# Gate pairs on the queue of ScalarE, a reordered step from U to V, and 13 adds of the late tile in 12 V tiles

**Trace summary.** How to read it: one execution, slowest core, us unless ns; L and a number is a source line. 1 busy time by engine, 2 the same in 40 slices (tenths; PEclk the granted TensorE clock), 3 DMA queues, 4 the chain that set the end, 5 groups by cost and what they waited for, 6 DMA issues and landing times. The chain is left out here.

```text
span 4872.1 us, 67145 instructions
## 1 busy us (share of the span) xinstructions
PE 4554.3 (93%) x26277; PEld 3637.5 (75%) x26277; DVE 3635.2 (75%) x5490; ACT 1494.8 (31%) x1945; POOL 1570.4 (32%) x1387
## 2 busy tenths in 40 slices
PE   8999999999878888999998999999999958899998
PEld 8999999999755557997897555555555536677776
DVE  7767877777756665334567879798789877888987
ACT  4335555555422223223452000000000004344443
POOL 0000000000244440000011222356655546788860
PEclk9999999999878897999999999999999979999999
DMA  6643334333499995326567999999999999999995
GB/s 220 196 139 117 117 117 121 118 117 116 140 337 349 348 342 214 109 106 215 186 241 282 418 421 417 400 395 386 401 405 402 402 402 350 410 408 409 407 411 214
DMA packets 365747, 1376.64 MB, mean 283 GB/s; under 512 B 87572, under 2 KB 135204, under 8 KB 253944
## 3 DMA queue, kind: packets, MB, share of 16 engines
q0 software_dynamic: 138128, 725.54, 37.2%
q1 hardware_dynamic: 196616, 614.86, 35.2%
q10 hardware_dynamic: 30688, 31.96, 2.0%
HBM read 1277.05 MB, written 111.36 MB: 285 GB/s over the span
## 5 line engine op out<-in xcount | busy, mean ns | idle before, releaser
L2670 PE MATMUL i_ps<-f_xT,i_ut 128*128 128x384 f32 x4096 | 1325.0, 487 | 54.5 <-DMA i_ut<-in_u_tiles 53.9
L2670 PEld LDWEIGHTS i_ps<-f_xT,i_ut 128*128 128x128 f32 x4096 | 779.1, 190 | 598.4 <-issue 57.3
L441 PE MATMUL a_acc<-a_xo,a_wh 128*128 128x288 f32 x5904 | 1193.7, 297 | 25.4 <-DVE a_wl L780 13.5
L441 PEld LDWEIGHTS a_acc<-a_xo,a_wh 128*128 128x128 f32 x5904 | 946.0, 188 | 40.8 <-issue 20.4
L441 PE MATMUL a_acc<-a_xo,a_wl 128*128 128x288 f32 x2952 | 869.1, 294 | 0.0
L780 DVE TENSOR_TENSOR a_wl<-a_w,a_wh 128x1024 fp32r<-128x1024 f32 x363 | 444.8, 1225 | 195.7 <-ACT a_wh L590 173.8
L3092 POOL DMA_INDIRECT i_row<-in_expert_v,f_ei x320 | 482.8, 1509 | 232.2 <-DVE i_sum L2918 86.0
L441 PEld LDWEIGHTS a_acc<-a_xo,a_wl 128*128 128x128 f32 x2952 | 556.7, 189 | 0.0
L2918 DVE SCALAR_TENSOR_TENSOR i_ps<-i_row,i_cf,i_ps 128x2048 f32<-128x2048 f32 x190 | 447.5, 2355 | 130.1 <-DMA i_row<-in_expert_v,f_ei 120.3
L590 ACT CAST a_wh<-a_w 128x1024 fp32r<-128x1024 f32 x363 | 379.6, 1048 | 417.4 <-PE a_acc L441 369.7
L2909 DVE CUSTOM_DVE_ANT_0 i_row<-i_row,i_ps 128x2048 f32<-128x2048 f32 x192 | 430.2, 2285 | 75.1 <-DMA i_row<-in_expert_u,f_ei 73.0
(11 more groups left out here) (404 smaller groups left out, 6831.1 us busy)
## 6 DMA issues: line engine op xcount, KB each, us to landing
i_ut<-in_u_tiles SPq DMA_DIRECT2D x128, 1024.0 KB, 9.5
i_ut<-in_expert_v SPq DMA_DIRECT2D x128, 1024.0 KB, 12.9
a_w<-in_w_in SPq DMA_DIRECT2D x210, 512.0 KB, 4.0
f_w<-in_w_out SPq DMA_DIRECT2D x32, 1024.0 KB, 5.1
f_w<-in_w_query SPq DMA_DIRECT2D x32, 1024.0 KB, 5.2
tmp_Ha<-i_ho ACTq DMA_DIRECT2D x128, 192.0 KB, 9.2
tmp_uT<-a_out POOLq DMA_DIRECT2D x62, 288.0 KB, 4.0
tmp_Wd<-in_zeros SPq DMA_DIRECT2D x16, 1024.0 KB, 9.1
```

The costliest lines, as they stand in the source:

```text
L441: made = nc.tensor.matmul(bank(b), weights, x[:, k, :], start=(first and k == 0 and t == 0), stop=(last and k == HALF_K - 1 and t == 2), s ...
L2670: last = nc.tensor.matmul(p_h[:, e % 2, 0:ND], ut[:, e % RU, k * P:(k + 1) * P], xT[:, k, :], start=(k == 0), stop=(k == KT - 1))
```

**Starting point.**

- median of 3 runs: 4875.83 us (4872.77 to 4880.73)
- profiled execution, own time: 4873.94 us
- its span: 4872.1 us
- granted TensorE clock, mean: 0.963
- PE busy: 4554.3 us (93%)
- DVE busy: 3635.2 us (75%)
- ACT busy: 1494.8 us (31%)
- POOL busy: 1570.4 us (32%)
- DMA: 1376.64 MB, mean 283 GB/s
- U part ends, V part starts (first V matmul): 4046.4 us, 4058.8 us
- last V matmul ends: 4847.5 us

**Task.**

```python
def peer(x, w_query, sub_keys, expert_u, expert_v):
    ...
    def block(xb):                       # 128 tokens
        ...
        experts = jnp.take_along_axis(cand_i, best_j, axis=-1)     # (tokens, 8 heads, 16)
        gates = jax.nn.softmax(best_s, axis=-1).astype(xb.dtype)
        act = jax.nn.gelu(jnp.einsum('thkd,td->thk', expert_u[experts], xb), approximate=False)
        return jnp.einsum('thk,thkd->td', gates * act, expert_v[experts])
...
xp = layer_norm(DEEPNORM_ALPHA * xp + peer(xp, *peer_w), ln2_g[i], ln2_b[i])
```

**Change tried.**

- The loads of the gate pairs move from SyncE's queue to ScalarE's. SyncE no longer waits for the scatters ahead of U tile 122; ScalarE does, between evictions 121 and 122, and loads pairs 0 and 1 there. Pair n + 3 is loaded in V tile 2n + 1, behind v_hi.
- At the step, gate_hi(0) comes before eviction 127, gate_mul(0), gate_mul(1) and gate_lo(0) come among the last adds of tile 4, and v_lo(0) stands ahead of finish(4).
- GpSimd gathers the late tile's first eight V rows before it waits for the stored dots and takes the first sixteen picks.
- The late tile's adds go at 13/12 a V tile instead of 9/8; finish, squares, root and norm go from V tiles 120 to 126 to tiles 125 to 127.

```diff
-        adds_by = lambda e: 0 if e < 6 else min(PICKS, (e - 5) * 9 // 8)
-        gelu_at = [5] + [4 + 16 * u * 8 // 9 for u in range(1, 8)]
+        adds_by = lambda e: 0 if e < 6 else min(PICKS, (e - 5) * 13 // 12)
+        gelu_at = [5] + [4 + 16 * u * 12 // 13 for u in range(1, 8)]
@@ SyncE
-                def gate_tiles(n):
-                    if n >= 2:
-                        sp.wait_ge(gl_out, n - 1)
-                    sp.dma_start(hb[:, n % 2, :, :], dr["Ha"][n, :, :, 0:NV]).then_inc(hw_in[n % 2], 16)
-                    sp.dma_start(wb[:, n % 2, :, :], dr["Wd"][n]).then_inc(hw_in[n % 2], 16)
...
-                        if e == NE - 6:
-                            sp.wait_ge(routed, 4)
-                            sp.wait_ge(placed, 16 * 2 * PICKS)
-                            for m in range(4):
-                                sp.wait_ge(h_stored[m], 16)
-                            gate_tiles(0)
-                            gate_tiles(1)
...
-                sp.wait_ge(hi_out, 1)
-                sp.dma_start(qt[0:TS, :, :].rearrange("p a b -> p (a b)"), x1[TS:P, 1, :]).then_inc(hi_in, 16)
-                for m in range(4):
-                    sp.wait_ge(h_stored[m], 16 * (NE // 4))
-                gate_tiles(2)
                 for e in range(4, NE):
                     load_v(e)
-                    if e % 2 == 1 and e // 2 + 1 < NG:
-                        gate_tiles(e // 2 + 1)
+                    if e == 4:
+                        sp.wait_ge(hi_out, 1)
+                        sp.dma_start(qt[0:TS, :, :].rearrange("p a b -> p (a b)"), x1[TS:P, 1, :]).then_inc(hi_in, 16)
@@ ScalarE
+                def gate_tiles(n):
+                    if n >= 2:
+                        act.wait_ge(gl_out, n - 1)
+                    for e in (2 * n, 2 * n + 1):
+                        act.wait_ge(h_stored[e % 4], 16 * (e // 4) + 16)
+                    act.dma_start(hb[:, n % 2, :, :], dr["Ha"][n, :, :, 0:NV]).then_inc(hw_in[n % 2], 16)
+                    act.dma_start(wb[:, n % 2, :, :], dr["Wd"][n]).then_inc(hw_in[n % 2], 16)
...
                     for e in range(8):
+                        if r == 15 and e == 2:
+                            act.wait_ge(routed, 4)
+                            act.wait_ge(placed, 16 * 2 * PICKS)
+                            gate_tiles(0)
+                            gate_tiles(1)
                         if r == 15 and e == 5:
                             gate_gelu(0)
                             gate_gelu(1)
+                        if r == 15 and e == 7:
+                            gate_hi(0)
                         evict(8 * r + e)
-                gate_hi(0)
                 act.wait_ge(e_done, NE + 4)
-                for m in range(4):
-                    act.wait_ge(h_stored[m], 16 * (NE // 4))
                 v_hi(0)
+                gate_tiles(2)
                 for e in range(NE):
                     n = e // 2
                     if e + 1 < NE:
                         v_hi(e + 1)
+                    if e % 2 == 1 and n + 3 < NG:
+                        gate_tiles(n + 3)
...
-                    if e == 121:
+                    if e == 125:
                         square(LATE)
-                    if e == 123:
+                    if e == 126:
                         root(LATE)
@@ VectorE
                     for k in range(8):
+                        if c == 47 and k == 5:
+                            gate_mul(0)
+                            gate_mul(1)
+                        if c == 47 and k == 7:
+                            gate_lo(0)
                         add(4, 8 * (c - 40) + k)
                     hooks(c)
-                gate_mul(0)
-                gate_mul(1)
+                v_lo(0)
                 finish(4)
-                v_lo(0)
-                gate_lo(0)
+                for m in range(4):
+                    dve.wait_ge(h_stored[m], 16 * (NE // 4))
...
-                    if e == 120:
+                    if e == 125:
                         finish(LATE)
-                    if e == 122:
+                    if e == 126:
                         variance(LATE)
-                    if e in (124, 125, 126):
-                        norm(LATE, e - 124)
+                    if e == 127:
+                        for part in range(3):
+                            norm(LATE, part)
@@ GpSimd
                 pool.wait_ge(routed, 4)
+                for k in range(R):
+                    gather(first_v[LATE] + k, io["expert_v"], ei[:, LATE, k:k + 1])
                 for m in range(4):
                     pool.wait_ge(h_stored[m], 16 * (NE // 4))
                 for k in range(UN):
                     pick(k)
-                for k in range(R):
-                    gather(first_v[LATE] + k, io["expert_v"], ei[:, LATE, k:k + 1])
```

**Effect.** The kernel needs nearly the same time, 0.31% more.

The changed kernel takes 4892.45 us (median of 20 runs, 4880.48 to 4907.05) against 4878.59 us for the kernel before (20 runs on the same chips): ratio 1.0031, 95% interval 1.0023 to 1.0038. It is 0.31% slower, about 15 us, where 20 us less were forecast. The profiled execution has a span of 4883.7 us (before 4872.1).

What follows compares the result with a forecast made beforehand. The prediction took the DMA engines, not TensorE, to bound the kernel where the change acts. Its terms, -12 us at the step, -11 at the end and +3 for the cost, gave -20 us: 4856 us, between 4836 and 4871.

Steps and rivals of the forecast that it cites:

- I give it nothing: V part: the gate pairs' own queue shortens ScalarE's waits, VectorE waits for gathered rows instead; no gain counted.
- The step from U to V: Between U and V: the late tile's first eight gathers come first and fill 13 us of idle DMA time; -12 us.
- the V start: Start of V, behind tile 4's adds: expected within a few us of 4058.82, as gathers keep the DMA engines full.
- The stall of the last U tiles: TensorE's 53.86 us before the last U tiles, from SyncE holding loads back for the scatters: goes or shrinks.
- The pace and the tail: End of V: 13/12 adds a tile put the last gathers about four V tiles later, filling idle DMA time; -11 us.
- a crowded end: Last V tiles: finish and squares meet in tile 125, the norm in the last can delay v_hi and finish; +3 us.
- the 52 idle us at the end: Last 92 us: DMA share 0.57 idle, some 18 us of it behind the last matmul, some 11 of the rest fillable.
- The rival named for the slower side: V: ScalarE's ordered waits delay start and end, a third queue takes gathers' bandwidth; about 4888 us, chance of slower 0.08.

**Why the prediction missed.**

**The step that failed: "I give it nothing".** The prediction put the gate pairs' new queue down as neutral, since the DMA engines were full (share 1.02, 409 GB/s) and ScalarE's waits for the pairs would only turn into VectorE's waits for rows. It cost about 31 us (25 to 37 by the intervals of the two ratios, an estimate), and that is the main cause of the outcome. With the pairs' loads alone put back on SyncE's queue the kernel took 4866.42 us, 0.9967 of the time before, against 1.0031 with them on ScalarE's. With the old pace in both, the queue made 23 us (1.0025 against 0.9977).

What was overlooked is that only a pair's arrival has a deadline. A pair (256 packets of 1 KB and 128 of 2 KB by the layout of Ha and Wd) is issued when the buffers come free and needed two V tiles later, 12 us. On its own queue its second half landed 14.5 us after issue, 15.3 before, so ScalarE's waits were not shortened (114.9 us, before 111.6, over 4160 to 4780 us); the V tiles, which were hardly ever waited for, came in 8.9 us instead of 13.4. So the new queue gave bandwidth to those who had slack. With the V tiles ahead, little was left to load when a pair came late. Full DMA engines were also taken for a law. They stay full only while someone issues: in one such stall a late pair held gelu, v_lo and the adds, all three queues ran out of work, and the rate fell to 145 GB/s for 4 us. Over 4160 to 4720 us 11 stretches of 2 us fell under 300 GB/s, in six places; in the kernel before, and with the pairs on SyncE's queue, none did, although its pairs landed no sooner (15.8 us from issue to the last signal, against 15.1). At 409 GB/s what was not moved in those stretches is 13 us (an estimate) of the 19 us by which V tiles 8 to 120 took longer (698.3 against 679.4). Over 4160 to 4780 us the rate was 396 GB/s instead of 409, and the granted clock 0.96 instead of 0.98 with the pairs on SyncE's queue.

Two parts of the cost are told apart. ScalarE issued a pair 0.66 us (median) after its buffers were free, SyncE 0.03 us; issued a tile earlier by ScalarE, the kernel took 1.0011 of the time before, so some 10 us may be that, but the two intervals overlap. The rest hangs on packet size on a third queue: with the same bytes all in 2 KB packets (one half read from the wrong array) it was gone, 0.9944, level with 0.9955 for such packets on SyncE's queue; on SyncE's queue the same edit brought 6 us only. That the size alone does it, and not the array read from, is not shown. In the mixture a pair went through in a burst (390 of its about 412 packets in 4 us, beside 96 and 85 of the other queues) and then waited for a few stragglers: the 24th of its 32 landing signals came 8.5 us after issue, the last 15.1 us (medians). In 2 KB packets it got as many packets as the others (197, 210 and 249 in 8 us), and the two were 14.0 and 15.0 us. The explanation tried first, one turn for each packet between the larger ones of the other queues, fits the second and not the first, and it had the pair landing in about 10 us. Why the mixture comes in a burst with stragglers stays open.

The Trainium skill says in DMA: Bandwidth & Descriptors, section Issuing engines are not separate DMA queues, that transfers started by several engines share the same 16 DMA engines and that spreading them saves only the time of issuing. The traces agree that a third queue brings no bandwidth, 396 GB/s with three queues and 409 with two; here it even cost some. Its section Queues, rings and completion order has an engine go round the queues packet by packet, a packet being several descriptors. The even counts of the 2 KB run look like such turns; the 390 packets beside 96 and 85 would need turns of about four of the profile's packets, and no run here shows which.

**The step from U to V: right in size.** It was to bring 12 us by late gathers that fill idle DMA time, with the V start within a few us. With the step alone changed the kernel took 0.9977 of the time before, 11 us less (6.6 us of them at the start of the last V tile's v_lo in one profile each), and its DMA share from 4040 to 4060 us was 1.01 instead of 0.58. The first V matmul came 4.9 us after the start of tile 4's last add instead of 11.5; from one profile each, the start itself is within a few us of where it was. The stall of the last U tiles shrank from 53.86 to 26.25 us in the changed kernel, and tile 4's adds, behind which V starts, ended no sooner for it, as said.

**The pace and the tail: the mechanism holds, the size is not resolved.** 11 us were expected from later gathers, less 3 for a crowded end. With the pairs on SyncE's queue the new pace with its tail measured 5 us (0.9967 against 0.9977), with intervals that overlap, so neither the 8 us nor a gain at all is shown by the times. In the traces it is 15 us less over tiles 8 to 120 (679.4 against 694.5) and about 7 us back at the end: ScalarE's squares wait 4.9 us for finish in the same V tile 125, so that tile 127 starts 4.5 us late (10.1 us behind tile 126 instead of 5.6), and what follows the last v_lo takes 33.6 us instead of 30.7. Between the starts of tiles 8 and 120 both kernels moved nearly the same bytes (276.59 and 277.26 MB), at 407 and 399 GB/s: with the old pace the last row was gathered at 4755 us and the rate fell to 320 GB/s over 4760 to 4780 us, with the new one it stayed at 415. So the gain is idle DMA time behind the last gather that was filled, as the prediction had it; 15 us instead of 11, and 7 back instead of 3. (The last V matmul of the kernel before ended at 4850.26 us, not at 4847.5, so of the 52 idle us at the end 16 and not 18 lay behind it; nothing hangs on that.) On ScalarE's queue it was lost: 1.0031 with the new pace, 1.0025 with the old.

**The rival named for the slower side**, 4888 us, was close in time (4892.45) by luck. It had ScalarE's waits for the scatters and for finish as causes, which the runs put at no loss (the step as a whole gained) and about 5 us, and a third queue that takes bandwidth from gathers. The gathers were not slowed: 11.5 us to landing before, 11.2 after. The queue hurt through the gate pairs themselves. Put right, the sum is -11 for the step, -5 for the pace and +31 for the queue: +15 us. The three terms are differences of measured ratios in one order, so they add up by themselves; taken in the other order they are -11, +23 for the queue at the old pace and +3 for the pace on ScalarE's queue.

**What to carry to other kernels.**

Before a load moves to a queue of its own, ask which loads have a deadline and which have slack: a second or third queue shares the same DMA engines, and it may well speed up the loads that nobody waits for. When DMA engines are full, look for the one small transfer whose buffer loop is only two deep, and at the last part of it to land. Here moving such a load, with not a byte more, cost 31 us, and the DMA share hardly showed it (1.00 against 1.02); the rate in stretches of 2 us did. And where one edit has several parts, price each alone: here a gain of 11 us, and perhaps one of 5, hid behind a loss of 31.

**What the hardware showed that was not expected.**

- 256 KiB + 256 KiB in 1 KB and 2 KB packets on a third queue ran in a burst, 390 packets in 4 us beside 96 and 85, with stragglers up to 10 us behind; in 2 KB packets alone they got 197 in 8 us, as many as each of the busy queues, and landed together. Between the two kernels lay 42 us.
- After a stall of 5.25 us TensorE's granted clock was 0.50 for the next 4 us: twelve matmuls took 2.08, 1.91 and 1.41 us by fours instead of 1.10 each, so this stall cost about 2 us more.
